# Decode attention with key pages turned in 32x32 blocks by VectorE and scores as sixteen 32x32 TensorE tiles

### What does this kernel compute?

```python
D_MODEL, SEQ, DEC_BATCH, DEC_SEQ, PAST_LEN, PAGE_SIZE = 1024, 512, 8, 8, 1024, 128
B_HEADS, B_DH, B_VD = 8, 64, 128          # 16 key heads of 64, 8 value heads of 128, all fp32
past_k = cache_k[page_table].reshape(bs, past_len, 2 * B_HEADS, B_DH)
past_v = cache_v[page_table].reshape(bs, past_len, B_HEADS, B_VD)
k_all = concatenate([past_k, k_new], axis=1); v_all = concatenate([past_v, v_new], axis=1)

def block(args):                          # inside diff_attention
    qi, pi = args
    s = einsum('bqhd,bkhd->bhqk', qi, k).astype(float32) * scale
    s = where(k_pos[None, None, None, :] <= pi[None, None, :, None], s, -inf)
    p = softmax(s, axis=-1).reshape(B, B_HEADS, 2, QB, s.shape[-1])
    a = p[:, :, 0] - lam * p[:, :, 1]
    return einsum('bhqk,bkhe->bqhe', a.astype(v.dtype), v)
```

### What was edited?

VectorE turns each key page in one instruction, as 32x32 blocks within the partition groups of 32, from `Kr` to `KT2`; no bank and no copy by ScalarE or VectorE is involved. Afterwards the partitions of a group of 32 hold 32 channels of the 32 keys of that group, so the scores contract 32 channels at a time: for each of eight head groups (`q`), four channel quarters (`c`), and four key groups (`a`) one 32x32 tile with 256 key columns, each key group on its own row group and bank. GpSimd lays the padded queries out for this (`QR`), in 16 more copies for each sequence. The scores stand in four banks of 272 columns; their maximum takes two reductions, and their exponential two instructions.

```diff
-            def turn_pages(s, first, h0, n):
-                for h in range(h0, h0 + n):
...
-                    for c in range(4):
-                        q = 4 * (h % 2) + c
-                        last = tr(PS[:, K_BANK[h % 2], c * P:(c + 1) * P], Kr[:, j % KRING, q * P:(q + 1) * P])
-                    last.then_inc(k_tr, 1)
-
-            def d_scores_mm(s, parts):
-                for c in parts:
...
-                    for r in range(2):
+            def d_scores_mm(s, r):
+                if r == 0:
+                    pe.wait_ge(d_q, s + 1)
+                    for b in range(4):
+                        mm(PS[:, 3 + b, PAST // 4:WD], ident_b, new_b[:, ST * s + 16 * b:ST * s + 16 * b + 16], True, False)
+                    for b in range(4):
+                        for q in range(H):
+                            j = q % 4
+                            mm(PS[32 * j:32 * j + 32, 3 + b, PAST // 4:WD], QD_all[:, 32 * q:32 * q + 32],
+                               KTn[:, q, 16 * b:16 * b + 16], False, q >= 4)
+                    pe.wait_ge(k_ev, NPG * s + NPG)
+                for c in range(4):
+                    for a in range(4):
+                        rows = slice(32 * a, 32 * a + 32)
                         for j in range(4):
                             q = 4 * r + j
-                            rhs = KT[:, q, c * 512:(c + 1) * 512] if c < 2 else KTn[:, q, :]
-                            last = mm(PS[32 * j:32 * j + 32, 4 + c, 0:512 if c < 2 else ST],
-                                      QD_all[:, 32 * q:32 * q + 32], rhs, r == 0 and c < 2, r == 1)
-                    if c == 2:
-                        last.then_inc(d_sc, 1)
+                            w = 24 + 32 * q - 16 * r - 8 * (c // 2)
+                            last = mm(PS[32 * j:32 * j + 32, 3 + a, 0:PAST // 4], QR[rows, c, w:w + 32],
+                                      KT[rows, :, q, c, :], r == 0 and c == 0, r == 1 and c == 3)
+                if r:
+                    last.then_inc(d_sc, 1)
...
                 prompt_scores(p, 0)
-                turn_pages(p, first, 0, 4)
                 if not first:
                     d_turn_probs(s)
                 for qt in range(1, NT):
                     prompt_scores(p, qt)
-                    turn_pages(p, first, 4 * qt, 2)
                     turn_probs(p, qt - 1)
-                    turn_pages(p, first, 4 * qt + 2, 2)
                     values(p, qt - 1)
...
-                d_scores_mm(p, (1,))
+                d_scores_mm(p, 0)
                 turn_probs(p, NT - 1)
-                d_scores_mm(p, (0, 2))
+                d_scores_mm(p, 1)
                 values(p, NT - 1)
...
-            def k_odd(s, j):
-                dve.wait_ge(k_tr, 2 * NPG * s + (2 * j + 2))
-                copy(KT[:, 4:8, j * PAGE:(j + 1) * PAGE], PS[:, K_BANK[1], :].rearrange("p (q n) -> p q n", q=4)
-                     ).then_inc(k_evD, 1)
+            def k_turn(s, j):
+                if s:
+                    dve.wait_ge(d_sc, s)
+                dve.wait_ge(ld_kp[j], 16 * s + 16)
+                V.transpose(KT2[:, j, :], Kr[:, j % KRING, :]).then_inc(k_ev, 1)
 
             def d_max(s):
                 dve.wait_ge(d_sc, s + 1)
-                V.tensor_reduce(dnm, d_scores, AX.X, ALU.max, negate=True).then_inc(d_mx, 1)
+                link(V.tensor_reduce(dm4, d_scores, AX.X, ALU.max))
+                V.tensor_reduce(dnm, dm4, AX.X, ALU.max, negate=True).then_inc(d_mx, 1)
...
-            def k_even(s, j):
-                act.wait_ge(k_tr, 2 * NPG * s + (2 * j + 1))
-                copy(KT[:, 0:4, j * PAGE:(j + 1) * PAGE], PS[:, K_BANK[0], :].rearrange("p (q n) -> p q n", q=4)
-                     ).then_inc(k_evA, 1)
...
-                f(Pd, d_scores, ACT.Exp, bias=dnm, accum_out=dl).then_inc(d_ex, 1)
+                f(Pd[:, 0:PAST].rearrange("p (j a t) -> p a j t", j=NPG, a=4),
+                  d_scores[:, :, 0:PAST // 4].rearrange("p a (j t) -> p a j t", j=NPG), ACT.Exp, bias=dnm, accum_out=dl)
+                f(Pd[:, PAST:PAST + ST].rearrange("p (a t) -> p a t", a=4), d_scores[:, :, PAST // 4:WD], ACT.Exp,
+                  bias=dnm, accum_out=dl2).then_inc(d_ex, 1)
...
                         ins = copy(dst, src[:, 4 * v:4 * v + 4, :])
+                for turn in range(4):
+                    link(ins)
+                    for a in range(4):
+                        c = (a + turn) % 4
+                        dst = QR[32 * a:32 * a + 32, c, 24:280].rearrange("p (q x) -> p q x", q=H)[:, :, 0:TS]
+                        ins = copy(dst, QT[32 * c:32 * c + 32, :, SEQ + TS * s:SEQ + TS * (s + 1)])
                 ins.then_inc(d_q, 1)
```

More of the change, by code:

```diff
@@ L45 @@
 KRING = 4
+WD = PAST // 4 + NS * TS // 4
 EPS = 1e-6
@@ L196, in yoco_step @@
         nmx, lsum, rl, cmix = small(4, 2), small(4, 2), small(4, 2), small(4)
-        dnm, dl, drl = small(1), small(1), small(1)
+        dm4, dnm, dl, dl2, drl = small(4), small(1), small(1), small(1), small(1)
         def joined(a, b):
@@ L292, in yoco_step @@
         o = O_NT
-        KT = at(o, H, PAST); o += H * PAST
+        KT2 = at(o, NPG, D); KT = KT2.rearrange("p j (q c t) -> p j q c t", q=H, c=4); o += NPG * D
         Vr = at(o, NPG, D); o += NPG * D
@@ L300, in yoco_step @@
         QD, QD_all = at(o, 2, 144), at(o, 288); o += 288
+        QR, QR_all = at(O_C + C_PROMPT, 4, 280), at(O_C + C_PROMPT, 4 * 280)
         sel = at(o, ST); o += ST
@@ L365, in yoco_step @@
             "psc", "pmx", "pex", "pam", "pat", "pae", "ppv", "poe"))
[L366 to L370, removed]
+        k_ev, d_q, d_sc, d_mx, d_ex, d_pt, d_pe, d_pv, d_o, d_ov, d_sel = (sem(n) for n in (
+            "k_ev", "d_q", "d_sc", "d_mx", "d_ex", "d_pt", "d_pe", "d_pv", "d_o", "d_ov", "d_sel"))
+        d_scores = PS[:, 3:7, 0:WD]
         yt_done, yt_evac = sem("yt_done"), sem("yt_evac")
@@ L635, in k_page @@
                 page(cache_k, Kr[:, j % KRING], ld_kp[j], bass.ds(NPG * s + j, 1) if dyn else slice(NPG * s + j, NPG * s + j + 1),
-                     k_tr if dyn or s or j >= KRING else None, 2 * NPG * s + (2 * (j - KRING) + 2))
+                     k_ev if dyn or s or j >= KRING else None, NPG * s + (j - KRING + 1))
             def v_page(s, j):
@@ L1255, in d_scores_mm @@
-            def d_scores_mm(s, parts):
-                for c in parts:
[L1257 to L1260, removed]
-                    if c == 2:
-                        pe.wait_ge(d_o, s + 1)
-                        mm(PS[:, 6, 0:ST], ident_b, new_b[:, ST * s:ST * (s + 1)], True, False)
-                    for r in range(2):
+            def d_scores_mm(s, r):
[12 more added lines that the diff above has]
+                        rows = slice(32 * a, 32 * a + 32)
@@ L1275, in d_turn_probs @@
                 for j in range(NPG):
-                    tr(PS[:, 4 + j // 4, (j % 4) * P:(j % 4 + 1) * P], Pd[:, j * P:(j + 1) * P])
-                tr(PS[0:ST, 6, P:2 * P], Pd[:, PAST:PAST + ST]).then_inc(d_pt, 1)
+                    tr(PS[:, 3 + j // 2, (j % 2) * P:(j % 2 + 1) * P], Pd[:, j * P:(j + 1) * P])
+                tr(PS[0:ST, 7, 0:P], Pd[:, PAST:PAST + ST]).then_inc(d_pt, 1)
             def d_values(s, steps):
@@ L1287, in d_values @@
                     for g in range(4):
-                        last = mm(PS[32 * g:32 * g + 32, 4, 0:2 * P].rearrange("p (r e) -> p r e", r=2),
+                        last = mm(PS[32 * g:32 * g + 32, 7, 2 * P:4 * P].rearrange("p (r e) -> p r e", r=2),
                                   PTd[0:k, j, 32 * g:32 * g + 32], v[:, :, g, :], j == 0, j == NPG)
@@ L1294, in d_select @@
                 for r in range(2):
-                    last = mm(PS[:, 6, ST + 32 * r:ST + 32 * r + 32], Od[:, r * P:(r + 1) * P], sel[:, 32 * r:32 * r + 32])
+                    last = mm(PS[:, 7, P + 32 * r:P + 32 * r + 32], Od[:, r * P:(r + 1) * P], sel[:, 32 * r:32 * r + 32])
                 last.then_inc(d_sel, 1)
@@ L1334, in _ @@
             pe.wait_ge(o_sqP, H)
-            mm(PS[:, K_BANK[1], :], ones, hsq).then_inc(hn_mm, 1)
+            mm(PS[:, 2, :], ones, hsq).then_inc(hn_mm, 1)
             d_turn_probs(NS - 1)
@@ L1900, in p_out @@
                      PS[:, 2, 0:P]).then_inc(poe, 1)
-            def k_odd(s, j):
-                dve.wait_ge(k_tr, 2 * NPG * s + (2 * j + 2))
-                copy(KT[:, 4:8, j * PAGE:(j + 1) * PAGE], PS[:, K_BANK[1], :].rearrange("p (q n) -> p q n", q=4)
-                     ).then_inc(k_evD, 1)
+            def k_turn(s, j):
[3 more added lines that the diff above has]
+                V.transpose(KT2[:, j, :], Kr[:, j % KRING, :]).then_inc(k_ev, 1)
             def d_max(s):
                 dve.wait_ge(d_sc, s + 1)
-                V.tensor_reduce(dnm, d_scores, AX.X, ALU.max, negate=True).then_inc(d_mx, 1)
+                link(V.tensor_reduce(dm4, d_scores, AX.X, ALU.max))
+                V.tensor_reduce(dnm, dm4, AX.X, ALU.max, negate=True).then_inc(d_mx, 1)
             def d_rl(s):
```

(34 more changed lines are left out.)

### What does the profiler show before the change?

The page is one execution under the profiler, slowest core; times in us unless marked ns, Lnnn a source line. Parts: engine busy times, 40 slices in busy tenths (PEclk is TensorE's granted clock), DMA queues, the critical chain, the costliest instruction groups (busy, mean ns, idle before and its releaser), DMA issues.

```text
span 1925.4 us, 36328 instructions
## 1 busy us (share of the span) xinstructions
PE 1832.1 (95%) x14073; PEld 1686.9 (88%) x14073; DVE 992.6 (52%) x1661; ACT 637.8 (33%) x1111; POOL 819.8 (43%) x708
## 2 busy tenths in 40 slices
PE   7999999999989999999999998898989999999997
PEld 6999998889969999999997785555559999999997
DVE  5899455565464524533566345555552551452442
ACT  4432324444323322222233323434442432222222
POOL 5456434333455635545570000000028654563556
PEclk9999999999989999999999998999999999999999
DMA  5222210001473223232222315777743322222321
GB/s 146 66 77 77 77 30 23 1 1 47 122 209 97 78 77 89 86 88 77 68 75 107 130 64 189 274 283 284 274 148 110 110 79 84 85 79 77 89 65 53
DMA packets 244831, 201.83 MB, mean 105 GB/s; under 512 B 7573, under 2 KB 217751, under 8 KB 244481
## 3 DMA queue, kind: packets, MB, share of 16 engines
q1 hardware_dynamic: 235556, 170.48, 29.5%
q10 hardware_dynamic: 9164, 29.80, 4.2%
HBM read 187.72 MB, written 12.53 MB: 104 GB/s over the span
## 4 chain that ended last, share of the span: by engine, by line
PE 80%; DVE 6%; ACT 4%; issue 3%; ACTq 1%; POOL 1%; DMA 1%; SPq 0%; DVEq 0%; POOLq 0%
PE PS L690 76%; PE PS L693 3%; ACT f L2006 2%; DVE f L1398 2%; ACT f L2009 1%; DVE f L1470 1%; DMA f<-in_cache_k 1%; ACTq L2389 1%; ACTq L2387 1%; POOL r L2490 0%; DVE r L1731 0%; DVE f L1395 0%; DVE f L1614 0%; DVE f L1885 0%; DVE r L1416 0%
## 5 line engine op out<-in xcount | busy, mean ns | idle before, releaser
L690 PE MATMUL PS<-r,r 128*128 128x288 f32 (+2 forms) x9120 | 1304.7, 304 | 10.1 <-DVE r L1416 3.3
L690 PEld LDWEIGHTS PS<-r,r 128*128 128x128 f32 x9120 | 1254.6, 189 | 43.6 <-issue 4.9
L1398 DVE TENSOR_TENSOR f<-PS,f 128x512 f32<-128x512 f32 (+9 forms) x433 | 208.2, 509 | 469.6 <-PE PS L690 456.0
L2625 POOL TENSOR_TENSOR r<-f,r 128x1024 fp32r<-128x1024 f32 x128 | 312.0, 2440 | 300.3 <-ACT r L2009 299.8
L2009 ACT ACTIVATE r<-f 128x1024 fp32r<-128x1024 f32 (+3 forms) x251 | 236.4, 953 | 436.8 <-PE PS L690 346.3
L690 PE MATMUL PS<-f,f 128*32 128x256 f32 (+13 forms) x2252 | 220.1, 363 | 19.6 <-ACT f L2009 10.0
L2009 ACT ACTIVATE f<-PS 128x512 f32<-128x512 f32 (+7 forms) x231 | 122.3, 553 | 285.3 <-PE PS L693 159.7
L2480 POOL TENSOR_TENSOR f<-f 128x1 f32<-128x1 f32 (+4 forms) x133 | 100.4, 755 | 264.7 <-PE PS L690 197.3
L693 PE MATMUL PS<-f,f 128*128 128x128 f32 (+7 forms) x1189 | 165.0, 280 | 43.1 <-ACT f L2009 17.1
L2006 ACT ACTIVATE f<-f 128x64 f32 (+7 forms) x212 | 99.7, 490 | 317.1 <-DVE f L1778 179.4
L2480 POOL TENSOR_TENSOR f<-f,f 128x512 f32<-128x512 f32 (+1 forms) x147 | 132.4, 921 | 164.8 <-ACT f L2009 73.9
(11 more groups left out here) (78 smaller groups left out, 746.0 us busy)
## 6 DMA issues: line engine op xcount, KB each, us to landing
f<-in_f_w_up SPq DMA_DIRECT2D x88, 512.0 KB, 3.8
f<-in_cache_k SPq DMA_DIRECT2D x64, 512.0 KB, 5.6
f<-in_cache_v ACTq DMA_DIRECT2D x56, 512.0 KB, 6.0
f<-in_a_w_in SPq DMA_DIRECT2D x32, 512.0 KB, 4.2
f<-in_f_w_down SPq DMA_DIRECT2D x32, 512.0 KB, 3.6
f<-in_a_w_out SPq DMA_DIRECT2D x16, 512.0 KB, 5.0
f<-in_w_kv SPq DMA_DIRECT2D x8, 1024.0 KB, 5.3
out<-f SPq DMA_DIRECT2D x13, 512.0 KB, 4.9
```

The costliest lines, as they stand in the source:

```text
L690: return nc.tensor.matmul(out, lhsT, rhs, start=start, stop=stop)
L1398: return V.tensor_tensor(out, a, b, op)
L2625: G_.tensor_tensor(upW.lo2[n], upW.raw2[n], upW.hi_f[n], ALU.subtract).then_inc(w_lo, 1)
```

### How long did it take before?

| what | value |
|---|---|
| median time of 3 runs | 1929.32 us (1927.45 to 1930.14) |
| profiled execution, its own time | 1927.71 us |
| its span in the profile | 1925.4 us |
| TensorE matmul busy (PE) | 1832.1 us, 95% |
| weight load busy (PEld) | 1686.9 us, 88% |
| VectorE busy (DVE) | 992.6 us, 52% |
| ScalarE busy (ACT) | 637.8 us, 33% |
| GpSimd busy (POOL) | 819.8 us, 43% |
| attention stretch 1260 to 1300 us, of 40 us | PE 36.30, DVE 21.01, ACT 15.53, POOL 3.88 us busy; granted clock 1.00; DMA engines 0.71 busy, 256 GB/s |

### Faster or slower?

New time over old: 1.0352, so slower.

The changed kernel takes 1996.55 us (median of 4 runs, 1994.02 to 2001.14) against 1929.39 us: a ratio of 1.0352, 95% interval 1.0331 to 1.0374. It is 67 us slower.

The account below looks back on a forecast made before the run. TensorE's work was taken to hang on a loop through the other engines. Added turning, copies, softmax and scores, less credited transposes, were summed to about +3.5 us per pair, 28 us over eight: 1955 us, range 1920 to 2000.

Parts of the forecast that it names:

- removed transposes: TensorE in attention: 64 fewer transposes, 8.6 us per pair, mostly run during waits; only 1 to 2 us credited to the path.
- faster case: All sixteen tiles overlap, scores stay at 3.8 us, removed transposes return 2.5 us per pair: about 1915 us; chance of faster 0.22.
- small products: Scores at the end of each pair, where TensorE alone is waited for: short records at 25 ns add 3.8 us.
- new keys' records: Part of the scores term: 64 records for the new keys take 1.6 us per pair instead of 0.4.
- VectorE's turning: Eight rows of 1024 per pair at 1.2 to 1.4 us each, delaying mixing and later maxima by about 1 us net.
- GpSimd's copies: 16 more copies of about 0.2 us before the square TensorE waits for; with the longer softmax about 1.5 us.
- longer softmax: Softmax of the decode scores takes three more instructions; together with GpSimd's copies about 1.5 us.
- loop through softmax, ScalarE's page issues and the scores: Sets TensorE's order of work in attention; ScalarE in it spends about 3.7 us twice a pair issuing value pages.

### Why was the prediction wrong?

The direction was right and the time lies inside the range, at its upper edge, but the size was wrong: 26 us forecast, 67 measured. That the range holds the time is due to its width: no term of the sum stood for TensorE's clock or for waits without a semaphore, and these are what the runs showed. Two causes make up the loss. The gaps that the removed transposes left, behind which TensorE's clock falls, cost 42 us where they were measured alone; the small score products cost 48 us where they were measured alone, and both together 65 us.

The written sum does not follow from its terms, either: 1 + 1.5 + 3.8 us, less a credit of 1 to 2 us, is 4.3 to 5.3 us per pair and 34 to 42 us over eight, not 3.5 and 28. The 1915 us of its faster case do not come out of its terms (1 + 1.5 - 2.5 us is nothing).

**The removed transposes: wrong in sign.** This is the step that failed. The prediction said of the 64 transposes per pair: "Most of the transposes run while TensorE would wait for the loop anyway, so I credit only 1 to 2 us of them to the path". Their place was read rightly, their effect was not. Work in a gap was taken to be worth nothing; it was what kept TensorE at 2.4 GHz. Without it TensorE is idle for 2.3 to 2.8 us several times a pair while the softmax runs, and its granted clock falls to 1.2 GHz after such gaps: the mean is 0.82 over 1220 to 1380 us, against 1.00 before. The price was taken in a kernel without the other costs. With the scores as 32 large products, with the new GpSimd copies for the first sequence only, and with 64 unused transposes per pair put into the gaps, the kernel took 1927.4 us; the same kernel without these transposes took 1969.2. The idle gaps alone cost 42 us, and a pair took 36.3 us instead of 30.5: 5.7 us lost where 1 to 2 were to be gained. The Trainium skill, page "TensorE: Matmul & The Clock Gate", section "HAM oscillation — how this bites in real kernels", tells of a kernel whose bursts of products are parted by waits for transfers, so that the clock falls again and again. The trace agrees, with waits for the softmax in their place: nine turns of probabilities took 1.20 us behind a filled gap and 2.18 behind an empty one.

**The small products: their price met, waits and clock left out.** The prediction gave 3.8 us more per pair: 2.6 for 256 short records at 25 ns in place of the old ones, and 1.2 for the new keys' records. In the kernel with the gaps filled and the copies for the first sequence only, putting the 128 small products in place of 32 large ones lengthened the end of a pair from 10.7 to 16.1 us, by 5.4, and the kernel from 1927.4 to 1974.9, by 48. In two pairs in which the clock stayed at 1.00 the products took 2.4 and 2.7 us more, waits taken off: near the 2.6 of the forecast. The prediction did not have the rest: 13.9/7 = 2.0 us per pair are waits in which no semaphore was outstanding, each of which ended 1.2 to 1.5 us after an instruction packet had landed, and by estimate 0.9 us are a clock of 0.91 instead of 1.00 at the end of the pairs. Of the 1.2 us for the new keys nothing was seen: the kernel with large products has the same 64 records for them, and the end of its pairs took 10.7 us against 10.6 before.

At full clock the records themselves were a little faster than priced: in the changed kernel's last pair 128 weight loads of 32x32 start at 1482.84 and the next group at 1485.53, 2.69/128 = 21 ns each. Weight loads of the kernel after:

```profile
1482.84 2.27 PEld L691 LDWEIGHTS PS<-f,f 32*32 32x32 f32 x128 [0.17 <-issue]
1485.53 0.97 PEld L691 LDWEIGHTS PS<-f,f 128*128 128x128 f32 x8 [0.41 <-issue]
```

In the kernel with large products and filled gaps a record over all 128 rows and the same 256 columns came every 58 ns (32 weight loads from 1351.26 to 1353.12 us). So row groups do work side by side, but not four at the price of one: at 21 ns, 256 small records make 5.4 us (by chance the figure of the growth above) and not the 3.8 of the old products. That is 1.6 us more, and 2.4 to 2.7 were measured: what else the small products cost at full clock is open, and that the forecast of 2.6 came so near is partly luck.

**The two causes overlap.** With both, and with the copies for the first sequence only, the kernel took 1992.7 us, 65 above 1927.4, not 42 + 48 = 90. This is why each repair alone looked weak: filling the gaps alone gave 11 us, the large products alone 21. How the two divide the 65 us was not settled.

**VectorE's turning: the time of one right, its cost absent.** Forecast were 1.2 to 1.4 us a page and 1 us net per pair; a page takes 1.22 us, and with the other costs repaired a pair takes 30.5 us against 30.8 before, so nothing is left of the 1 us once the copies that went are set against it.

**GpSimd's copies: about right.** One takes 0.23 us where 0.2 was taken. Leaving out 16 of them for all but the first sequence gave 4 us in the changed kernel and, with the gaps filled as well, 10 us (1985.1 to 1974.9), 0.5 to 1.3 us per pair; 1.5 was forecast, together with the longer softmax.

**The way to a faster kernel was not found.** Even with all these costs repaired, the kernel is within 0.2% of the one before (0.9978 to 0.9999), with 64 unused transposes in the place of the old ones. The prediction's loop through softmax, ScalarE's page issues and the scores would account for it, as TensorE still waits up to 1.5 us for ScalarE behind the filled gaps; no run tested it, and what the old transposes cost on the path stays open.

### What carries over to other kernels?

Before work is taken from TensorE, look at what will stand in its place: if it is a wait of a few microseconds that comes back every round, price the products behind it at half clock (here 1.20 us became 2.18), or leave something in the gap. Splitting a product into four times as many small ones keeps the columns streamed but not the time: count records, at the rate of the shortest records in the trace, and look for waits that nothing in the profile explains. When two repairs each gain little, try them together before either is dropped.

### What did the runs show that was not expected?

- Transposes with an unused result raised TensorE's speed in the work around them: 64 more per pair took the granted clock of 1220 to 1380 us from 0.81 to 1.00 and 42 us off the kernel.
- The clock fell to half behind gaps of 2.3 to 2.8 us with work between them: the two kernels with large products and no filled gaps ran at 0.77 and 0.81. In the kernel with small products and filled gaps it fell in the midst of work, too: 0.50 at 1453 us, with TensorE busy without a break since 1450.64, where a gap of 1.65 us ended.
- A dense run of small products waited up to 3.1 us with no semaphore outstanding, eight times in 1180 to 1460 us, and each wait ended 1.2 to 1.5 us after the end of a packet of 0.02 MB on the instruction queue. The Trainium skill, page "Runtime: NRT & Kernel Launch", section "Instruction fetch mechanics", says that an engine fetches its instructions in blocks of 16 KiB over a DMA queue of its own and that this is mostly hidden. Here it seems not to have been hidden: the times fit in all eight waits, though no run varied the fetch.
